# Row fetches that begin with the gate stage, gate products on ScalarE, constants loaded during the projection

**Profiler page.** One profiled execution on the slowest core, in us unless ns is written; L12 is line 12 of the kernel. 1 busy time (PEld: TensorE's weight loads), 2 busy tenths in 40 slices (PEclk: granted clock), 3 DMA queues, 4 the chain that ended last, 5 costly groups with the idle time before them and its releaser, 6 DMA issues. The chain is left out here.

```text
span 3928.8 us, 46712 instructions
## 1 busy us (share of the span) xinstructions
PE 3275.3 (83%) x17014; PEld 2498.8 (64%) x17014; DVE 2523.9 (64%) x5636; ACT 1089.0 (28%) x2099; POOL 1704.9 (43%) x1327
## 2 busy tenths in 40 slices
PE   6999478999985877296677999988999998999897
PEld 5889357778873766295455666666666665666554
DVE  3000267777742899895998777777777777776333
ACT  3111133433422111084112222222222222222221
POOL 0000000000000233295777777777777777676553
PEclk9999689999996888698888999999999999999999
DMA  3222301111113010078999999999999999999887
GB/s 134 85 91 76 123 32 47 53 36 46 37 36 114 22 32 11 3 205 263 351 352 356 411 392 392 384 407 392 391 393 379 411 388 397 383 391 363 327 337 266
DMA packets 303458, 914.67 MB, mean 233 GB/s; under 512 B 30358, under 2 KB 114478, under 8 KB 285596
## 3 DMA queue, kind: packets, MB, share of 16 engines
q0 software_dynamic: 167088, 608.95, 39.8%
q1 hardware_dynamic: 133804, 302.61, 21.8%
q10 hardware_dynamic: 2368, 0.53, 0.1%
HBM read 848.84 MB, written 64.32 MB: 232 GB/s over the span
## 5 line engine op out<-in xcount | busy, mean ns | idle before, releaser
L1025 POOL DMA_INDIRECT ex_row_u<-in_u_rows,eid_u x576 | 730.4, 1268 | 352.1 <-DVE ex_dots L1100 190.8
L1031 POOL DMA_INDIRECT ex_row_v<-in_v_rows,eid_v x576 | 719.0, 1248 | 289.0 <-issue 154.2
L1100 DVE CUSTOM_DVE_ANT_0 ex_row_u<-ex_row_u,ex_h2n 128x1024 f32<-128x1024 f32 x576 | 701.0, 1224 | 21.9 <-DMA ex_row_u<-in_u_rows,eid_u 21.9
L1211 PE MATMUL ex_psum_v<-ex_a_hi,ex_v_hi 128*128 128x512 f32 x1024 | 427.9, 418 | 157.0 <-DVE ex_y L1153 142.5
L1153 DVE TENSOR_TENSOR ex_y<-ex_y,ex_psum_v 128x512 f32<-128x512 f32 x504 | 339.5, 683 | 213.5 <-PE ex_psum_v L1211 180.1
L1195 PE MATMUL ex_psum_u<-h2d_hi,ex_u_hi 128*128 128x512 f32 x1024 | 411.2, 402 | 31.5 <-DMA ex_spike<-in_consts 25.3
L665 POOL TENSOR_TENSOR rt_w_lo<-rt_w_raw,rt_w_hi 128x1024 fp32r<-128x1024 f32 x16 | 37.6, 2365 | 869.7 <-ACT rt_w_hi L431 869.7
L1211 PE MATMUL ex_psum_v<-ex_a_lo,ex_v_hi 128*128 128x512 f32 x1024 | 414.8, 405 | 0.0
L1179 PE MATMUL ex_psum_g<-ex_row_v,ex_mask 128*32 128x512 f32 x2304 | 324.5, 688 | 108.3 <-ACT ex_mask L1064 89.9
L1211 PE MATMUL ex_psum_v<-ex_a_hi,ex_v_lo 128*128 128x512 f32 x1024 | 414.4, 405 | 0.0
L1195 PE MATMUL ex_psum_u<-h2d_lo,ex_u_hi 128*128 128x512 f32 x1024 | 403.2, 394 | 0.0
(11 more groups left out here) (298 smaller groups left out, 5700.1 us busy)
## 6 DMA issues: line engine op xcount, KB each, us to landing
ex_u_raw<-in_u SPq DMA_DIRECT2D x64, 1024.0 KB
ex_v_raw<-in_v SPq DMA_DIRECT2D x64, 1024.0 KB
gates<-gt_out SPq DMA_DIRECT2D x8, 4096.0 KB, 15.9
ex_gate<-gates SPq DMA_DIRECT2D x64, 512.0 KB
mx_pj<-proj SPq DMA_DIRECT2D x9, 1796.0 KB, 7.4
proj<-pj_out SPq DMA_DIRECT2D x63, 225.0 KB, 2.0
pj_w_raw<-in_w_in SPq DMA_DIRECT2D x6, 1800.0 KB, 7.7
ex_row_u<-in_u_rows,eid_u POOLq DMA_INDIRECT x576
```

Source lines behind the costliest of these rows:

```text
L1025: nc.gpsimd.indirect_dma_start(row_u[:, r % UR, :], None, u_rows, bass.IndirectOffsetOnAxis(eid_u[:, r:r + 1], 0)).then_inc(u_row[r % UR], 16)
L1031: nc.gpsimd.indirect_dma_start(row_v[:, r % VR, :], None, v_rows, bass.IndirectOffsetOnAxis(eid_v[:, V_TOK[r]:V_TOK[r] + 1], 0)).then_inc( ...
L1100: nc.vector.tensor_tensor_reduce(row_u[:, r % UR, :], row_u[:, r % UR, :], h2n[:, n % 2, :], 1.0, 0.0, ALU.mult, ALU.add, dots[:, n % 2, r ...
L1211: last = nc.tensor.matmul(psum_v[:, i % VB, :], a[:, j, d * P:(d + 1) * P], b[:, (s - 1) % 2, j, :], start=(m == 0), stop=(m == 3 * JG - 1))
```

**Starting point.**

- median of 3 runs: 3929.94 us (3920.34 to 3931.42)
- the profiled execution's own time: 3930.59 us
- its span in the trace: 3928.8 us
- TensorE busy: 3275.3 us (83%)
- VectorE busy: 2523.9 us (64%)
- GpSimd busy: 1704.9 us (43%)
- ScalarE busy: 1089.0 us (28%)
- moved by DMA: 914.67 MB

**Computes.**

```python
qh = (xb @ peer_wq).reshape(PEER_BLOCK, PEER_HEADS, 2, PEER_HALF)
s = jnp.einsum('thpc,hpkc->thpk', qh, peer_keys)
sv, si = lax.top_k(s, PEER_TOPK)
cand = sv[:, :, 0, :, None] + sv[:, :, 1, None, :]
cid = si[:, :, 0, :, None] * N_KEYS + si[:, :, 1, None, :]
cv, ci = lax.top_k(cand.reshape(...), PEER_TOPK)
eid = jnp.take_along_axis(cid.reshape(...), ci, axis=-1)
gate = jax.nn.softmax(cv, axis=-1)
u = jnp.take(peer_u, eid, axis=0)
vv = jnp.take(peer_v, eid, axis=0)
a = gelu(jnp.einsum('td,ted->te', xb, u)) * gate
return jnp.einsum('te,ted->td', a, vv)
```

**Change tried.**

1. The fetches and all work on fetched rows become a class `Gathered`, whose methods `on_dve`, `on_act`, `on_pe`, `on_pool` and `on_sp` are called at places of one timetable that spans the gate stage (16 half blocks, 16 fetches each) and the dense steps (64, and 4 for the tail, the other 896 fetches spread evenly). GpSimd's fetches get places as well. 152 fetches of u come first instead of 144; the buffers hold 8 rows of u and 8 of v instead of 6 and 10.
2. The gate stage is unrolled. VectorE makes both comparisons of every unit of 4 tokens, from SBUF instead of a copy in PSUM; ScalarE scales the second one by the gate, in place, and copies the result; GpSimd only fetches. 3 slots of 4 tokens instead of 4.
3. Routing turns the choices of the 512 dense tokens alone, in one pass, and the fetch numbers of v in a transpose of their own.
4. The mixer's constants are loaded by GpSimd during the projection.
5. The first u block of the dense steps is no longer loaded ahead, during the gate stage; `ex_gate` and one half of `ex_act_f` reuse the memory of `sel_i`, `sel_j` and `sel_g`.

```diff
@@ project @@
+        @block.gpsimd
+        def _(pool):
+            mc.load(pool, I)
@@ route, TensorE, end of routing @@
+            pe.wait_ge(named, 1)
+            for t in range(GT):
+                nc.tensor.transpose(qp[:, 1, t * P:(t + 1) * P], rest[:, t, :], ident[:, :])
+            nc.tensor.transpose(sp_[:, 1, 0, :], rest[:, PT, :], ident[:, :]).then_inc(sel_turned, 1)
...
-                for t in range(NT):
-                    bank = (qp[:, t // 4, (t % 4) * P:(t % 4 + 1) * P] if s % 2 == 0 else sp_[:, t // 4, t % 4, :])
+                for t in range(GT, PT):
+                    n = t - GT
+                    bank = sp_[:, 0, n, :] if s == 1 else qp[:, s, n * P:(n + 1) * P]
@@ gate_matrices @@
             G.first_loads(sp)
...
+            for i in range(UNITS):
+                if i >= OH // 4:
+                    dve.wait_ge(multiplied, i + 1 - OH // 4)
+                nc.vector.tensor_tensor(hot_j[:, slot(i), :], each_key, spread(sel_j, i), ALU.is_equal)
+                nc.vector.tensor_tensor(one_i[:, slot(i), :], each_key, spread(sel_i, i),
+                                        ALU.is_equal).then_inc(compared, 1)
+                if i % 2:
+                    G.on_dve(dve, G.table.GATES + i // HALF, i % HALF // 2)
...
+            for half in range(2 * NB):
+                for place in range(2):
+                    G.on_pool(pool, G.table.GATES + half, place)
...
+            def gate(i):
+                act.wait_ge(compared, i + 1)
+                for r in range(4):
+                    at = hot_j[:, 4 * i % OH + r, :]
+                    last = nc.scalar.activation(at, at, ACT.Copy, scale=sel_g[:, 4 * i + r:4 * i + r + 1])
+                last.then_inc(gated, 1)
+            gate(0)
+            gate(1)
+            for i in range(UNITS):
+                if i + 2 < UNITS:
+                    gate(i + 2)
+                act.wait_ge(multiplied, i + 1)
+                nc.scalar.activation(out[b % 2][:, :, 4 * q:4 * q + 4], ...).then_inc(copied, 1)
+                if i % 4 == 3:
+                    G.on_act(act, G.table.GATES + i // HALF, i % HALF // 4)
@@ Timetable @@
-UR, VR = 6, 10
+UR, VR = 8, 8
+IN_GATES = 16
-    AHEAD = P + 16
-    DUE = 10
+    AHEAD = P + 24
+    DUE = 7
+    LANDING = 5
+    GATES, DENSE = 0, 2 * NB
+        left = (len(fetches) - IN_GATES * 2 * NB) / GROUPS
+        self.rates = [IN_GATES] * (2 * NB) + [left] * (GROUPS + self.TAIL)
+        for f in fetches:
+            kind, r = f
+            n, k = r // P, r // 4
+            slot_free = dot_at.get(r - UR, 0.0) if kind == "u" else quad_at.get((r - VR) // 4, 0.0)
+            fetched = self.put("pool", self.rows, max(fetched, slot_free, self.due(f, 0)), f)
+            here = max(self.due(f, self.DUE), fetched + self.LANDING / self.rates[int(fetched)])
+            if kind == "u":
+                t = dot_at[r] = self.put("dve", self.dots, here, r)
...
+            elif r % 4 == 3:
+                quad = quad_at[k] = self.put("pe", self.quads, max(here, ready[n], free[n - 1], quad), k)
+                self.put("act", self.masks, quad, k, before=True)
@@ experts @@
+                sp.dma_start(u_raw[:, :, :, :], u[0]).then_inc(u_loaded, 16)
+                for s in range(ALL):
+                    for place in range(2):
+                        G.on_pool(pool, at(s), place)
+                act.wait_ge(u_loaded, 16)
+                nc.scalar.activation(u_hi[:, :, :, :], u_raw[:, :, :, :], ACT.Copy).then_inc(u_high, 1)
@@ mix @@
-                act.wait_ge(consts, 16 * 7)
-                act.wait_ge(gain_loaded, 16 * H_DN)
                 nc.scalar.activation(dn_small[:, 2, :], dn_small[:, 0, :], ACT.Exp).then_inc(setup, 1)
```

More of the change, by code:

```diff
@@ L693, with gate_matrices @@
 GROUPS = NK // JG
[L694 to L709, removed]
+def gate_matrices(nc, sel_i, sel_j, sel_g, iota128_d, gates, G):
+    OH = 12
     with ExitStack() as ctx:
@@ L733, in gate_matrices, with spread, slot @@
         Q = GB // 4
+        UNITS = NB * Q
+        HALF = Q // 2
         block = ctx.enter_context(nc.Block())
[L736 to L742, removed]
         @block.sync
         def _(sp):
+            G.first_loads(sp)
             sp.dma_start(iota[:, :], iota128_d).then_inc(consts, 16)
[L747 to L754, removed]
+            for b in range(NB):
+                for half in range(2):
+                    G.on_sp(sp, G.table.GATES + 2 * b + half, 0)
+                sp.wait_ge(copied, (b + 1) * Q)
+                sp.dma_start(gates[:, :, b, :].rearrange("g i x -> i g x"),
+                             out[b % 2][:, :, :].rearrange("p (g j) t -> p g (j t)", j=JG)).then_inc(stored[b % 2], 16)
+            sp.wait_ge(stored[0], 16 * ((NB + 1) // 2))
             sp.wait_ge(stored[1], 16 * (NB // 2))
-        def spread(keys, b, q):
-            return keys[:, bass.ds(b * GB + DBASE + 4 * q, 4)].unsqueeze(2).to_broadcast([P, 4, NK])
+        def spread(keys, i):
+            return keys[:, 4 * i:4 * i + 4].unsqueeze(2).to_broadcast([P, 4, NK])
+        def slot(i):
+            return slice(4 * i % OH, 4 * i % OH + 4)
         @block.vector
@@ L763, in _ @@
             dve.wait_ge(consts, 16)
[L764 to L781, removed]
@@ L787, in _ @@
         @block.gpsimd
         def _(pool):
[L789 to L796, removed]
@@ L817, in _ @@
-            body(0, True)
-            with pe.Fori(1, NB) as b:
-                body(b, False)
+            for i in range(UNITS):
+                pe.wait_ge(gated, i + 1)
+                if i >= 4:
+                    pe.wait_ge(copied, i - 3)
+                for r in range(4):
+                    s = 4 * i % OH + r
+                    last = nc.tensor.matmul(psum[:, i % 4, r, :], one_i[:, s, :], hot_j[:, s, :], start=True, stop=True)
+                last.then_inc(multiplied, 1)
+                if i % 4 == 3:
+                    G.on_pe(pe, G.table.GATES + i // HALF, i % HALF // 4)
@@ new lines, in _ @@
+            gate(0)
+            gate(1)
+            for i in range(UNITS):
+                b, q = i // Q, i % Q
+                if i + 2 < UNITS:
+                    gate(i + 2)
+                if q == 0 and b >= 2:
+                    act.wait_ge(stored[b % 2], b // 2 * 16)
+                act.wait_ge(multiplied, i + 1)
+                nc.scalar.activation(out[b % 2][:, :, 4 * q:4 * q + 4],
+                                     psum[:, i % 4, :, :].rearrange("p t j -> p j t"), ACT.Copy).then_inc(copied, 1)
+                if i % 4 == 3:
+                    G.on_act(act, G.table.GATES + i // HALF, i % HALF // 4)
@@ L858 @@
 T_ROWS = [P] * GT + [DEC]
[L859 to L860 removed]
+IN_GATES = 16
 class Timetable:
[L867 to L871 removed]
+    AHEAD = P + 24
+    DUE = 7
+    LANDING = 5
+    GATES, DENSE = 0, 2 * NB
+    TAIL = 4
+    PLACES = dict(
+        gates=dict(dve=(0.12, 0.37, 0.62, 0.87), act=(0.45, 0.95), pe=(0.5, 0.99), pool=(0.0, 0.5), sp=(0.97,)),
+        dense=dict(dve=(0.1, 0.2, 0.28, 0.38, 0.46, 0.55, 0.65, 0.75, 0.85, 0.95), act=(0.08, 0.24, 0.42, 0.6),
+                   pe=(0.22, 0.44, 0.68, 0.92), pool=(0.0, 0.5), sp=(0.96,)))
@@ L873, in __init__ @@
     def __init__(self):
-        self.fetches = [("u", r) for r in range(self.AHEAD)]
+        fetches = [("u", r) for r in range(self.AHEAD)]
         for r in range(GTOK):
             if r + self.AHEAD < GTOK:
-                self.fetches.append(("u", r + self.AHEAD))
-            self.fetches.append(("v", r))
-        place = {f: n for n, f in enumerate(self.fetches)}
-        self.steps = STEPS + 3
-        self.times = {e: [(s + f, s, n) for s in range(self.steps) for n, f in enumerate(fs)]
-                      for e, fs in self.PLACES.items()}
@@ L883, in __init__ @@
-        self.dots, self.gelus, self.gates, self.turns, self.weights = {}, {}, {}, {}, {}
-        self.masks, self.quads, self.adds = {}, {}, {}
-        ready, free, now = 0.0, 0.0, 0.0
-        for n in range(TILES):
-            for r in range(T_BASE[n], T_BASE[n] + T_ROWS[n]):
-                ready = self.put("dve", self.dots, (place["u", r] + self.DUE) / self.PER, r)
-            ready = self.put("act", self.gelus, ready, n)
-            ready = self.put("dve", self.gates, ready, n)
-            ready = self.put("pe", self.turns, ready, n)
-            ready = self.put("act", self.weights, ready, n)
-            for m in range(TQ[n]):
-                k = T_BASE[n] // 4 + m
-                due = max(ready + 0.05, free + 0.05, now, (place["v", 4 * k + 3] + self.DUE) / self.PER)
-                now = self.put("pe", self.quads, due, k)
-                self.put("act", self.masks, now, k, before=True)
-            free = self.put("dve", self.adds, now, n)
+                fetches.append(("u", r + self.AHEAD))
@@ new lines, in __init__ @@
+            fetches.append(("v", r))
+        self.position = {f: n for n, f in enumerate(fetches)}
+        left = (len(fetches) - IN_GATES * 2 * NB) / GROUPS
```

(128 more changed lines are left out.)

485 lines of the change are left out of this document (208 added, 277 removed).

**After the run.** The kernel now needs 7.1% more time.

The changed kernel takes 4202.8 us (4200.3 to 4206.9), the kernel before 3926.1 us in the same comparison: 1.0706 times as long, 95% interval 1.0686 to 1.0727. It is 7.1% slower. The forecast had the direction and missed the size: the range ended at 4080 us.

What follows compares the result with a forecast made beforehand. It took full DMA engines to set the old dense steps and TensorE the new ones, with fetches lengthening the gate stage. Sum: 3930 + 308 - 200 - 36 - 20 = 3982 us, between 3880 and 4080 us.

Steps and rivals of the forecast that it cites:

- gate stage: Stage before the dense steps: 256 moved row fetches lengthen it from 147 to 455 us, 308 us more.
- dense steps: 64 steps after the gate stage: 28.8 us each, 1843 us in place of about 2042, 200 us less.
- smoother start: Beginning of the dense stage: a smoother start saves a further 20 us.
- up to the gate stage: Before the gate stage: constants loaded during the projection save about 30 us, shorter routing ends 6 us; 36 us less.
- end: After the dense steps: the forecast's sum holds no term for it, a change of 0 us.
- 435 us of VectorE: Gate stage: 256 comparisons of 0.68 us and 201 dots of 1.22 us plus 0.08 us accumulator reads.
- 453 us of transfers: Gate stage: 134 MB of fetches, 343 us at 391 GB/s, plus 110 us of the stage's own transfers.
- DMA share of 1.00: Dense steps before the change: full DMA engines set the 30.9 us step; with 14 fetches instead of 18, TensorE sets it.
- 27.4 us of TensorE: Each dense step: 22.8 us of dense products plus 4.6 us of quads on TensorE.
- 1.4 us of stalls: Each dense step: TensorE's stalls, like those before but somewhat fewer, within the 28.8 us step.
- two quads a step at 2.3 us: Each dense step: about two quads of some 2.3 us of TensorE each add 4.6 us.
- this effect: First dense steps before the change: over 34 us each because VectorE had 18 dots in each.

**Why the forecast had the direction right and the size wrong.**

**The main cause.** The change moves some 250 of 1152 row fetches, with about 200 dots and 12 quads, out of the dense steps, which transfers hardly held, into the gate stage, whose length VectorE then sets. Its price shows best when the fetches of the dense steps are spread evenly (ten places to a step for GpSimd in place of the two of the diff), with the move and without it. With it the gate stage (first gate matmul to first dense product) takes 500.6 us, without it 236.7: 264 us more. The dense stage (first to last dense product of u) takes 1971 us with it and 2053 us without, 82 us less, and what lies behind it 66 in place of 90 us. The whole kernel takes 4192.4 us with the move and 4033.5 us without, 159 us lost. Most of the rest of the 277 us is the rebuilt kernel without any moved fetch: 4033.5 us against 3922.8 us before, 111 us. Of these the gate stage has 75 us (161.7 to 236.7), now that VectorE makes every comparison and ScalarE all 512 gate products; ScalarE is busy 210 of 211 us in it. The part behind the last dense product has 28 us, the dense stage 20 us, and the earlier start gives 21 us back; which of the other edits (buffers, lead of u) do this was not tried.

**Where the forecast and the traces part.** The forecast added 52 us, the two traces differ by 270 us:

| part (us) | forecast | measured | missed by |
|---|---|---|---|
| gate stage | +308 | +338 | 30 |
| dense steps (28.8 us each; smoother start) | -200 - 20 | -56 | 164 |
| up to the gate stage | -36 | -21 | 15 |
| end | 0 | +9 | 9 |

**The gate stage: right, somewhat small, and for the wrong reason.** The forecast put it at 455 us in place of 147. It reckoned 435 us of VectorE and 453 us of transfers, and took the longer. It was the other way round: without any row transfer the stage kept its length (499.0 us of 500.2), while with each dot cut to one column it lost 55 us and the DMA share went to 1.00. VectorE was in fact busy for 386 us only, since dots that follow one another start every 1.14 us and not every 1.30, and comparisons every 0.60 us and not every 0.68. What filled the rest is the order of work. The changed kernel's timetable puts eight dots in a row between two groups of comparisons; here are the last of eight, the first comparisons and what waited for them:

```profile
1801.96 1.22 DVE L968 CUSTOM_DVE_ANT_0 ga_row_u<-ga_row_u,ga_h2n 128x1024 f32<-128x1024 f32 x1
...
1803.11 0.69 DVE L745 TENSOR_TENSOR gt_hot_j<-gt_iota,sel_then_gate 128x512 f32<-128x512 f32 x1
1803.71 0.68 DVE L746 TENSOR_TENSOR gt_one_i<-gt_iota,sel_then_gate 128x512 f32<-128x512 f32 x1
...
1804.43 1.28 ACT L776 ACTIVATE gt_hot_j<-gt_hot_j,sel_then_gate 128x128 f32<-128x128 f32 x4 [8.43 <-DVE gt_one_i L746]
...
1805.76 6.11 PE L765 MATMUL gt_psum<-gt_hot_j,gt_one_i 128*128 128x128 f32 x32 [8.56 <-ACT gt_hot_j L776]
...
1807.87 0.69 DVE L745 TENSOR_TENSOR gt_hot_j<-gt_iota,sel_then_gate 128x512 f32<-128x512 f32 x1 [0.99 <-PE gt_psum L765]
```

ScalarE and TensorE stand still for 8.4 us and more, and VectorE then waits for them in its turn, since only three units of four tokens fit into the slots. The Trainium skill, page "TensorE: Matmul & The Clock Gate", section "Architectural detail: the array is 16× 32×32, not 1× 128×128", says that ScalarE and VectorE work through their queues strictly in order; these rows agree, the comparison that ScalarE needs stands behind dots that nobody waits for. VectorE's waits for gate matmuls are 83 us of the stage, and with its 386 us of work they nearly fill it. Of these 83 us, 58 fall between 1960 and 2120 us, where the first quads are due and TensorE itself waits 75 us for their masks. With the masks placed earlier VectorE's waits fell from 83 to 38 us and the stage to 479.6 us.

**The dense steps: the step that failed.** The forecast read the DMA share of 1.00 as the thing that sets a step of 30.9 us, and expected 28.8 us once only 14 fetches stood beside it: 27.4 us of TensorE and 1.4 us of stalls. The 48 steps in the middle took 31.1 us each before and 31.0 us after. TensorE's busy time per step came out as reckoned (1057 us of 1200 is 27.3 us of a 31 us step). The term that was wrong is the stalls: they were taken to shrink when the transfers left room, and they grew from 117 to 143 us in 1200 us, that is from 3.0 to 3.7 us a step. With no row transfers at all the kernel before still had 117 us of stalls and took only 0.95% less time. The engines' full share was work queued in time, not work waited for, and the chart of waits before said so: in these 1200 us no wait of TensorE named a DMA (over the gate stage and all the rest, 15 us of the quads' waits did). The stalls are TensorE's two waits for work that stands in order on the others. One is `ex_y`, on VectorE among dots and splits; with each dot cut to one column it fell from 54 to 28 us. The other is a mask behind ScalarE's work on the product that TensorE has just ended; ScalarE in the changed kernel just before TensorE's next quad at 2619.17 us:

```profile
2616.29 0.60 ACT L1120 ACTIVATE ex_act<-ex_psum_u 128x512 f32<-128x512 f32 x1 [3.38 <-PE ex_psum_u L1186]
2617.64 0.63 ACT L1103 ACTIVATE ex_a_hi<-ex_act 128x512 fp32r<-128x512 f32 x1 [0.76 <-DVE ex_act L1147]
2618.18 0.94 ACT L1008 ACTIVATE ga_mask<-ga_spike,ga_weight 128x32 f32<-128x32 f32 x4
```

The two hide one another: with masks early the waits for `ex_y` rose from 54 to 146 us and the dense stage was 12 us longer.

That the busy time came out right is in part luck. The forecast took two quads a step at 2.3 us. There were 1.75, and they took 2.5 us each, because most of those that follow a wait take 3.4 us and not 1.9, at a lower granted clock in the one shown in the last section.

**The 56 us that the dense stage did give back** come from its ends and not from its middle: 32 us from the first eight steps (271 us before, 239 after) and 14 us from the last seven. In the first eight steps the kernel before had 18 dots each and TensorE waited for VectorE's `ex_y`; the first two lines are before, the last two after:

```profile
PE ex_psum_v L1211 <- DVE ex_y L1153: 64.6, 8, 11.5
PE ex_psum_v L1211 <- DVE ex_y L1151: 14.5, 1, 14.5
```
```profile
PE ex_psum_v L1202 <- DVE ex_y L1166: 5.3, 1, 5.3
PE ex_psum_v L1202 <- DVE ex_y L1168: 5.3, 1, 5.3
```

VectorE was busy there for 236 of 271 us before and for 155 of 239 us after. Transfers had a part in it too: without any, these eight steps took 251.5 us in the kernel before, with all their dots. The forecast had this effect right in kind.

**What the forecast did not see.** The diff gives GpSimd two places to a dense step. The places of the dots follow from those, so the dots fall in bunches. Ten places in their stead are worth 189 us with 18 fetches to a step, and 10 us, no more than noise, with 14. The move of the fetches thus also hides a fault of the new timetable, which is why taking the move back alone (4222.9 us) seemed to show that it had paid.

**The start: right in kind, smaller than forecast.** Forecast -36 us, measured -21 us up to the first gate matmul in the two traces compared. It starts at 1665.5 to 1672.0 us in the three traces of the kernel before and its variants and at 1650.2 to 1657.1 us in seven of the changed one and its variants, so 8 to 22 us is what can be said. TensorE waited 13.5 us for the mixer's first load where it had waited 40.1 us, 27 us less (forecast 30).

**What to carry to other kernels.**

A full DMA share is no limit by itself: ask which wait ends last, and if no wait of the critical engine names a DMA, expect little from fewer transfers beside it (here 0.95% with no row transfer at all). Work moved from a long stage into a short one costs there all that it takes on the engine that is already busy there (here VectorE, whose comparisons and dots add up), and is paid back only by what it had cost before. When two parts of a change touch the same order of work, undo them together and apart: here the move of the fetches, taken back alone, moved the time by 20 us, the two fetch places alone by 10 us, and both together by 169 us.

**What the runs showed of the hardware.**

- A short wait can cost TensorE more than its length. In 1200 us of the changed kernel's dense steps, 39 quads that followed at once on other matmuls took 1.92 to 1.93 us each, and 29 that came after a wait of 2.9 us or more took 3.36 us on average. One of each, at a granted clock of 1.00 (2.4 GHz) and of 0.54, near the lower of the two levels (1.2 GHz):

```profile
2603.18 1.93 PE L1032 MATMUL ga_psum<-ga_row_v,ga_mask 128*32 128x512 f32 x16
2619.17 3.51 PE L1032 MATMUL ga_psum<-ga_row_v,ga_mask 128*32 128x512 f32 x16 [2.92 <-ACT ga_mask L1008]
```
```profile
2605.20:2616.20 11.00, 11.00 (x48) 1.00 0.90 333
2616.20:2619.10 2.90, 0.05 (x1) 0.98 1.02 405
2619.20:2622.70 3.50, 3.50 (x17) 0.54 1.03 420
```

  It does not always: in the same stretch of the kernel before, 4 of the 20 quads behind such a wait took 1.92 us. In the gate stage of the changed kernel, where TensorE is busy 217 of 475 us, the granted clock is 0.68; before, where it was busy 135 of 147 us, it was 0.96.
- Indirect fetches into 64 partitions moved little more than half of what those into 128 move in the same time of the DMA engines (172.83 MB in 67.8% of 1200 us against 365.22 MB in 77.1% in the kernel before, 142.51 MB in 55.1% against 284.93 MB in 61.0% in the changed one), and with them the kernel before took 4001.1 us in the one execution taken, where all 128 partitions take 3926 us.
- VectorE's dots of 1220 ns start 1.14 us apart when they follow one another (1800.82 to 1801.96 us), so they cost less than their durations and the 82 ns reads of the accumulator add up to. Comparisons of 0.69 us start 0.60 us apart (1803.11 to 1803.71 us).
